# Mixture-of-experts block: expert sums kept in four PSUM banks, one pair of banks for the up-projection, the gather taken from the residual, one more weight row loaded early

## The edit

`acc` keeps the residual throughout and is gathered from directly; the copy eviction (`take_hg`) does the rearrangement. Banks 0 to 3 hold the sums of all experts: they are opened and loaded with the residual in the third expert, and `scatter` adds into them. The up-projection of every expert but the second uses banks 4 and 5, the down-projection one bank (6), and bank 7 serves the gather and all transposes. The space of `h2` takes row 6 of the first expert, loaded during the mixers, so that the third expert's rows 6 and 7 are both loaded early. The last experts are summed in another order.

```diff
-        h2 = sb("h2", [P, TT, D])
+        hx = sb("hx", [P, 2048])
...
+        def z_bank(base, e):
+            return 2 if isinstance(base, int) and isinstance(e, int) and e == 1 else 4
...
             sp.wait_ge(proj_done, 5)
-            sp.dma_start(w1r[:, 6, :], w1_v[0, 1, 1, :, 0:2048]).then_inc(w1_in[3], 16)
-            sp.dma_start(w1r[:, 7, :], w1_v[2, 1, 1, :, 2048:4096]).then_inc(w1_in[3], 16)
+            load_w1(2, 3, 3)
...
             load_w1(0, 2, 2)
+            sp.dma_start(hx[:, :], w1_v[0, 1, 1, :, 0:2048]).then_inc(w1_in[3], 16)
             sp.wait_ge(half_mm, 1)
...
                 by_row(2, 0, range(6))
-                if isinstance(base, int):
-                    sp.wait_ge(w1_used, 7)
-                    sp.dma_start(w1r[:, 6, :], w1_v[2, 1, 1, :, 0:2048]).then_inc(w1_in[3], 16)
-                else:
+                if not isinstance(base, int):
                     next_w1(base, 2, 0, range(3, 4))
...
                 act.wait_ge(gathered, base + e)
-                nc.scalar.activation(hg, ps[:, 6, :], ACT.Copy).then_inc(hg_sb, 1)
+                nc.scalar.activation(hg.rearrange("p (j q) -> p j q", j=4), ps[:, 7, :].rearrange("p (q j) -> p j q", j=4),
+                                     ACT.Copy).then_inc(hg_sb, 1)
...
-            def add_back(hb, j, t):
-
-                for c in range(2):
-                    sl = acc[:, t, 512 * c:512 * c + 512]
-                    if c == 0:
-                        dve.wait_ge(scattered, 2 * hb + 2 * j + t + 1)
-                    ins = v.tensor_tensor(sl, ps[:, 4 + c, :], sl, ALU.add)
-                ins.then_inc(added[t], 1)
...
             def z_bias(base, e, par, free=True):
                 if free:
-                    pe.wait_ge(z_read, base + e - 1)
+                    pe.wait_ge(z_read, base + e)
...
-                        mm(ps[64 * c:64 * c + 64, 2 * par + n, :], sel_z[:, par, :], cols_z, start=True, stop=False)
+                        mm(ps[64 * c:64 * c + 64, z_bank(base, e) + n, :], sel_z[:, par, :], cols_z, start=True, stop=False)
...
                     for c in range(2):
-                        ins = mm(ps[64 * c:64 * c + 64, 6, :], onehotP[:, par, t, :],
-                                 h2[:, t, :].rearrange("p (j c q) -> p c j q", j=4, c=2)[:, c],
+                        ins = mm(ps[64 * c:64 * c + 64, 7, :], onehotP[:, par, t, :], acc[:, t, 512 * c:512 * c + 512],
                                  start=(t == 0), stop=(t == TT - 1))
...
-                        ins = mm(ps[at:at + 64, 4 + c, :], actT[:, k % 4, 64 * (k // 4):64 * (k // 4) + 64],
+                        ins = mm(ps[at:at + 64, 6, :], actT[:, k % 4, 64 * (k // 4):64 * (k // 4) + 64],
...
                 for c in range(2):
-                    ins = mm(ps[:, 4 + c, :], gT[:, c, P * t:P * t + P], ysb[:, c, :], start=not with_bias, stop=True)
-                ins.then_inc(scattered, 1)
+                    ins = mm(ps[:, 2 * t + c, :], gT[:, c, P * t:P * t + P], ysb[:, c, :], start=False, stop=False)
...
                 pe.wait_ge(gated_ready, base + 2 * j + 2)
-                pe.wait_ge(hg_sb, base + (NE - 1 if isinstance(j, int) and j == NE // 2 - 1 else 2 * j + 2))
+                pe.wait_ge(actT_sb, base + 2 * j + 1)
...
+                if last:
+                    pe.wait_ge(y_sb, base + e - 1)
+                    pe.wait_ge(gT_sb, hb + m)
+                    for t in range(TT):
+                        add_expert(t, 0, gT)
...
-                down_late(1, 4, actT_last, range(8), {0: 2, 4: 3, 6: 4, 7: 5}, hb, bank=6)
-                pe.wait_ge(gT_sb, hb + NE // 2)
+                down_late(1, 4, actT_last, range(4), {0: 2}, hb, 5)
                 pe.wait_ge(y_sb, base + e)
                 pe.wait_ge(y_dve, 3 * rb + 2)
-                add_expert(0, 0, gT_last).then_inc(part_sum, 1)
-                pe.wait_ge(part_sum, 4 * rb + 3)
+                for t in range(TT):
+                    add_expert(t, 0, gT_last)
+                down_late(1, 4, actT_last, range(4, 8), {4: 3, 6: 4, 7: 5}, hb, 5)
                 pe.wait_ge(y_sb, base + e + 1)
                 pe.wait_ge(y_dve, 3 * rb + 3)
-                add_expert(0, 1, gT_last, stop=True).then_inc(part_sum, 1)
-                add_pair(1, gT_last, stop=True).then_inc(scattered, 4)
+                for t in range(TT):
+                    add_expert(t, 1, gT_last, stop=True).then_inc(total[t], 1)
```

More of the change, by code:

```diff
@@ L229, in hybrid_block @@
         act_tr = sem("act_tr"); actT_sb = sem("actT_sb"); y_sb = sem("y_sb")
-        gT_tr = sem("gT_tr"); gT_sb = sem("gT_sb"); scattered = sem("scattered"); added = [sem(f"added{t}") for t in range(TT)]
+        gT_tr = sem("gT_tr"); gT_sb = sem("gT_sb"); total = [sem(f"total{t}") for t in range(TT)]
         shifted = sem("shifted")
-        y_dve = sem("y_dve"); part_sum = sem("part_sum"); based = sem("based"); fin_sq = sem("fin_sq"); fin_inv = sem("fin_inv"); fin_root = sem("fin_root"); res_ready = sem("res_ready")
+        y_dve = sem("y_dve"); opened = sem("opened"); based = sem("based"); fin_sq = sem("fin_sq"); fin_inv = sem("fin_inv"); fin_root = sem("fin_root"); res_ready = sem("res_ready")
         last_dma = sem("last_dma")
+        def z_bank(base, e):
+            return 2 if isinstance(base, int) and isinstance(e, int) and e == 1 else 4
         block = ctx.enter_context(nc.Block())
@@ L579, in _ @@
             for i in range(2):
-                nc.scalar.activation(hg[:, 256 * i:256 * i + 256], ps[:, 4, 256 * i:256 * i + 256], ACT.Copy).then_inc(first_copied, 1)
+                nc.scalar.activation(hg[:, 256 * i:256 * i + 256].rearrange("p (j q) -> p j q", j=2),
+                                     ps[:, 0, :].rearrange("p (q j) -> p j q", j=4)[:, 2 * i:2 * i + 2], ACT.Copy).then_inc(first_copied, 1)
             nc.scalar.activation(spare[:, 0:1], spare[:, 1:2], ACT.Sigmoid)
@@ L601, in take_y, with take_y_half @@
                 lo = 64 * par
-                nc.scalar.activation(ysb[lo:lo + 64, 0, :], ps[lo:lo + 64, 4, :], ACT.Copy)
+                nc.scalar.activation(ysb[lo:lo + 64, 0, :], ps[lo:lo + 64, 6, :], ACT.Copy)
                 hi = 64 - lo
-                nc.scalar.activation(ysb[hi:hi + 64, 1, :], ps[hi:hi + 64, 5, :], ACT.Copy).then_inc(y_sb, 1)
-            def take_y_half(base, e, par, bank=4):
+                nc.scalar.activation(ysb[hi:hi + 64, 1, :], ps[hi:hi + 64, 6, :], ACT.Copy).then_inc(y_sb, 1)
+            def take_y_half(base, e, par, bank):
                 act.wait_ge(w2_used, 4 * base + 4 * (e + 1))
@@ L637, in final @@
                 sigmoid(base, NE - 1)
-                take_y_half(base, NE - 3, 1)
+                take_y_half(base, NE - 3, 1, 6)
                 take_act(base, NE - 1, actT_last)
                 nc.scalar.activation(spare[:, 0:1], spare[:, 1:2], ACT.Sqrt)
-                take_y_half(base, NE - 2, 0)
-                take_y_half(base, NE - 1, 1, bank=6)
+                take_y_half(base, NE - 2, 0, 4)
+                take_y_half(base, NE - 1, 1, 5)
             def sweep(base, hb, start=False):
@@ L671, in _ @@
             root(0)
-            act.wait_ge(scattered, n * NE)
+            act.wait_ge(total[1], n)
             act.wait_ge(fin_inv, 1)
@@ L912, in count_sweeps @@
                 dve.wait_ge(count_mm, 1)
-                link(v.tensor_reduce(st[0:1, 76:77], ps[0:1, 5, 0:NE], AX.X, ALU.max))
+                link(v.tensor_reduce(st[0:1, 76:77], ps[0:1, 1, 0:NE], AX.X, ALU.max))
                 for i in range(1, SWEEPS):
@@ L958, in gated_one_hot, with swiglu @@
                 ins.then_inc(gated_ready, 1)
-            def swiglu(base, e, zb, free=True, lin=lin):
+            def swiglu(base, e, zb=4, free=True, lin=lin):
                 z = ps[:, zb:zb + 2, :].rearrange("p b n -> p (b n)").rearrange("p (q j a) -> p q j a", j=4, a=2)
@@ L973, in swiglu, with base_sum, step @@
                 v.tensor_tensor(lin, lin, sig, ALU.mult).then_inc(act_ready, 1)
-            def add_back(hb, j, t):
-                for c in range(2):
-                    sl = acc[:, t, 512 * c:512 * c + 512]
-                    if c == 0:
-                        dve.wait_ge(scattered, 2 * hb + 2 * j + t + 1)
-                    ins = v.tensor_tensor(sl, ps[:, 4 + c, :], sl, ALU.add)
-                ins.then_inc(added[t], 1)
-            def step(base, hb, m, par, first=False):
+            def base_sum(t):
+                dve.wait_ge(opened, t + 1)
+                v.tensor_copy(ps[:, 2 * t:2 * t + 2, :].rearrange("p b n -> p (b n)"), acc[:, t, :]).then_inc(based, 1)
+            def step(base, hb, m, par, first=False, residual=False):
                 e = 2 * m + par
@@ L987, in step @@
                 if not (first and par == 0):
-                    swiglu(base, e - 1, 2 * (1 - par), free=not (first and par == 1))
-                if par == 1 and not first:
-                    add_back(hb, m - 1, 0)
```

(130 more changed lines are left out.)

33 lines of the change are left out of this document (11 added, 22 removed).

## The program it belongs to

```python
mixed = jnp.concatenate([out_a, out_b], axis=-1)
x = x + jnp.einsum('bsm,md->bsd', mixed, w_out[layer])
h2 = rms_norm(x, norm2_gain[layer])
...
logits = (jnp.einsum('bsd,de->bse', h, w_router) + b_router).astype(jnp.float32)
top_val, top_idx = lax.top_k(logits, TOP_K)
...
for e in range(N_EXPERTS):                       # 32
    z = jnp.einsum('bsd,df->bsf', h, w1[e]) + b1[e]      # 1024 -> 2048
    glu = jnp.minimum(z[..., 0::2], SWIGLU_LIMIT)
    lin = jnp.clip(z[..., 1::2], -SWIGLU_LIMIT, SWIGLU_LIMIT)
    act = glu * jax.nn.sigmoid(SWIGLU_ALPHA * glu) * (lin + 1.0)
    out = out + combine[..., e:e + 1] * (jnp.einsum('bsf,fd->bsd', act, w2[e]) + b2[e])   # 1024 -> 1024
...
x = x + out
return rms_norm(x, final_gain)
```

## Where the time went without the edit

| | |
|---|---|
| median of three runs | 1082.01 us (1081.59, 1082.01, 1085.42) |
| span of the profiled execution | 1080.7 us, TensorE clock 0.986 granted |
| TensorE busy | 1039.1 us, 96% |
| VectorE, ScalarE busy | 302.9 us (28%), 157.1 us (15%) |
| read from HBM | 426.80 MB, 397 GB/s over the span |
| up-projection (L1361) | 2040 matmuls; TensorE idle before them 22.4 us, of it 22.0 for weights |
| down-projection (L1389) | 960 matmuls; idle before them 7.3 us, for weights |
| `add_back` (L981) | 56 on VectorE, 686 ns each |
| reading z (L967, L968) | 1048 and 1060 ns |

### One profiled run, no edit

One profiled execution on the slowest core, in us unless ns is written; L12 is line 12 of the kernel. 1 busy time (PEld: TensorE's weight loads), 2 busy tenths in 40 slices (PEclk: granted clock), 3 DMA queues, 4 the chain that ended last, 5 costly groups with the idle time before them and its releaser, 6 DMA issues.

```text
span 1080.7 us, 11540 instructions
## 1 busy us (share of the span) xinstructions
PE 1039.1 (96%) x4616; PEld 400.2 (37%) x4616; DVE 302.9 (28%) x704; ACT 157.1 (15%) x282; POOL 22.5 (2%) x29
## 2 busy tenths in 40 slices
PE   8999999999999999899998999898989899999997
PEld 7458454333333333233333333233333233333332
DVE  2455622422222222132221222221323222221231
ACT  1231333110101111101010111011101101111112
POOL 1212000000000000000000000000000000000000
PEclk9999999999999999999998999999999999999999
DMA  9886947999999999999999999999999999999995
GB/s 326 241 245 268 379 176 317 384 432 412 431 431 431 431 428 432 434 429 431 428 429 431 435 430 428 434 433 432 429 433 433 432 429 434 432 432 431 425 429 230
DMA packets 33050, 429.79 MB, mean 398 GB/s; under 512 B 4892, under 2 KB 6336, under 8 KB 16352
## 3 DMA queue, kind: packets, MB, share of 16 engines
q1 hardware_dynamic: 31104, 426.03, 93.6%
q10 hardware_dynamic: 1216, 1.70, 1.1%
q0 software_dynamic: 704, 1.71, 0.6%
HBM read 426.80 MB, written 2.62 MB: 397 GB/s over the span
## 4 chain that ended last, share of the span: by engine, by line
PE 70%; DMA 27%; DVE 1%; SPq 1%; issue 1%; ACT 0%; DVEq 0%
PE ps L1361 31%; DMA w1r<-w_mlp 22%; PE ps L1389 13%; PE ps L1430 5%; PE ps L1110 4%; PE ps L1339 3%; PE ps L1098 3%; DMA w2r<-w_mlp 2%; DMA w1r<-w_out 1%; PE ps L1157 1%; PE ps L1263 1%; PE ps L1232 1%; PE ps L1403 1%; DMA w1r<-w_in 1%; PE ps L1347 1%; PE ps L1369 1%
## 5 line engine op out<-in xcount | busy, mean ns | idle before, releaser
L1361 PE MATMUL ps<-w1r,arena 128*64 128x512 f32 x2040 | 484.9, 611 | 22.4 <-DMA w1r<-w_mlp 22.0
L1361 PEld LDWEIGHTS ps<-w1r,arena 128*64 128x64 f32 x2040 | 141.8, 139 | 285.8 <-issue 279.6
L1389 PE MATMUL ps<-w2r,arena 128*64 128x512 f32 x960 | 212.0, 593 | 7.3 <-DMA w2r<-w_mlp 7.3
L1389 PEld LDWEIGHTS ps<-w2r,arena 128*64 128x64 f32 x960 | 68.0, 137 | 147.1 <-issue 131.4
L981 DVE TENSOR_TENSOR acc<-ps,acc 128x512 f32<-128x512 f32 x56 | 36.1, 686 | 175.1 <-PE ps L1430 175.1
L973 DVE TENSOR_TENSOR arena<-arena 128x512 f32<-128x512 f32 x32 | 22.2, 692 | 163.5 <-ACT arena L593 163.4
L935 DVE TENSOR_TENSOR arena<-ps,cols 128x512 f32<-128x512 f32 x31 | 21.4, 692 | 139.3 <-PE ps L1347 139.3
L597 ACT ACTIVATE arena<-ps 128x512 f32<-128x512 f32 x31 | 18.5, 597 | 288.4 <-PE ps L1369 288.3
L1339 PE MATMUL ps<-h,arena 128*64 128x512 f32 x248 | 58.7, 592 | 0.0
L602 ACT ACTIVATE arena<-ps 64x512 f32<-64x512 f32 x29 | 17.2, 592 | 269.5 <-PE ps L1389 269.5
L1430 PE MATMUL ps<-arena 128*128 128x512 f32 x112 | 55.5, 618 | 0.0
(11 more groups left out here) (257 smaller groups left out, 579.4 us busy)
## 6 DMA issues: line engine op xcount, KB each, us to landing
w1r<-w_mlp SPq DMA_DIRECT2D x54, 4096.0 KB, 30.9
w2r<-w_mlp SPq DMA_DIRECT2D x32, 2048.0 KB, 18.7
w2r<-w_mlp SPq DMA_DIRECT2D x14, 4096.0 KB, 20.8
w1r<-w_mlp SPq DMA_DIRECT2D x17, 2048.0 KB, 10.3
w1r<-w_in SPq DMA_DIRECT2D x7, 2048.0 KB, 17.1
w1r<-w_mlp SPq DMA_DIRECT2D x12, 1024.0 KB, 8.3
w1r<-w_out SPq DMA_DIRECT2D x2, 2048.0 KB, 13.7
rel_table<-arena ACTq DMA_DIRECT2D x1, 1536.0 KB
```

Source lines behind the costliest of these rows:

```text
L1361: ins = mm(ps[64 * c:64 * c + 64, 2 * par + n, :], hgT[:, par, k % 4, 64 * (k // 4):64 * (k // 4) + 64], cols_z, start=False, stop=(k == 7))
L1389: ins = mm(ps[at:at + 64, 4 + c, :], actT[:, k % 4, 64 * (k // 4):64 * (k // 4) + 64], w2r[:, k // 2, col:col + 512], start=(k == 0), stop ...
```

## Timing with the edit

About level: a run takes 0.31% more time than it did.

The changed kernel is slower: 1085.55 us against 1082.23 us for the kernel before (medians of 19 runs each), ratio 1.0031 with a 95% interval of 1.0024 to 1.0037. The profiled execution of it is the slowest of the 19, 1088.63 us with a span of 1086.8 us: in its first 60 us the granted TensorE clock averages 0.97 (1.00 before; it is 0.50 from about 14.7 to 17.6 us), and the third expert starts 1.34 us later than in the profile before. Times of the later stages are therefore compared from the start of the third expert, 214.38 us before and 215.72 us after.

What follows compares the result with a forecast made beforehand. The prediction took the weight stream, about 431 GB/s, to set the pace from about 205 us. From 1082.0 us it took 1 us for the early row and 2 us at the end: 1079.0 us, range 1074.5 to 1082.8.

Steps and rivals of the forecast that it cites:

- TensorE thus has 1.5 us of slack per expert: Experts from about 205 us: weights take 29.2 us per expert, TensorE 27.7 us, so removed add-backs and waits buy nothing.
- the forecast's own 29.2 us each: Weight stream: time to transfer one expert's 12.58 MB at about 431 GB/s.
- the early row: Before 145 us: 1 MB (2.44 us of stream) loaded into less busy transfer engines; about 1 us gain counted on.
- The end: After the down-projections: no wait for bases and one expert's sum ahead of the last four rows; 2 us less.
- the wait that was to go: Summing at the end: the 0.85 us wait for the bases would no longer be needed.
- the last weights land just before their use: End of the kernel: late landing of the last weights limits the gain there to 2 us.
- The rival named in the prediction: Up-projections: shared banks stall TensorE by a 2.1 us read per expert, about 1097 us; chance of slower 0.07.
- the removal of the add-backs: Experts from about 205 us: dropping 56 add-backs of 686 ns on VectorE and their waits buys nothing.

## Looking back

### Why the prediction was wrong

The prediction was 1079.0 us, 3 us faster; measured were 3.3 us slower, 1085.55 us against 1082.23 us. Its sum was 1 us less for a weight row loaded early and 2 us less at the end. In their place the runs show about 2.2 us more for the opening of the sum banks, which the sum did not have, about 1.2 us more at the end, and no gain that shows from the row.

**The main cause is the place of the opening.** The four PSUM banks that now hold the sums from the third expert on must be opened by four bf16 products, about 1 us of TensorE work, and they stand ahead of the third expert's fourth row. The use of that row lets the weight queue issue its next 4 MB load. In the kernel before the queue had just enough left there, and the transfers went on at 419 GB/s from 225 to 230 us; after the change the load is issued 1.1 us later, the rate in that stretch falls to 324 GB/s, and by 305 us the stream is 0.40 MB behind the kernel before. With the opening and the loading of the residual left out, the kernel took 1083.37 us, 2.2 us less, two thirds of the loss; with the same work moved to the fourth expert it took 1083.72 us; and four idle products at that place made the kernel before 1.2 us slower (1083.97 against 1082.77 us). One pair of runs does not fit: with VectorE's block for further sweeps left out, leaving out the opening too took off only 0.4 us (1084.50 against 1084.88 us). The runs of the former spread over 4.4 us, so the price of 2.2 us is uncertain; that the place is what costs is shown by the other three.

**The step that failed: "TensorE thus has 1.5 us of slack per expert".** The forecast took the stream to set the pace from about 205 us on, and so gave small TensorE work in the experts no price; the opening does not occur in its sum. The slack is real from 500 us on, where TensorE idles 6% of the time. From 205 to 400 us it had none in the kernel before, where it was busy without a gap:

```profile
220.00:230.00 10.00, 10.00 (x50) 3.50 (x48) 1.58 (x5) 1.19 (x2) 0.00 (x0) 1.00 1.03 428
...
250.00:300.00 50.00, 50.00 (x236) 17.11 (x234) 12.82 (x27) 6.06 (x11) 0.00 (x0) 1.00 1.01 427
300.00:400.00 100.00, 100.00 (x458) 34.20 (x456) 26.77 (x55) 11.15 (x19) 0.00 (x0) 1.00 1.00 430
```

From the fifth to the eleventh expert a pair took 53.3 us, less than the 58.4 us that the weights of two experts need by the forecast's own 29.2 us each; TensorE set the pace there, and only from the twenty-first expert on did pairs take 58.3 us. The sign was on record in the kernel before: the queue's issues at 185.03, 191.77 and 198.64 us wait for TensorE's rows one after another, and the forecast used that only for the early row. A high busy share of the transfer engines did not show that enough was queued either: from 205 to 210 us it was 0.99 at 374 GB/s, short of the 431 GB/s of the middle.

**The early row: about 1 us of its 2.44 us was counted on, and none came.** It moved 1.03 MB ahead, and 190 to 195 us then shows a hole in the transfers, 282 GB/s for 360. Without the opening, 0.41 MB of lead was left at 305 us, 0.95 us at 431 GB/s and so the size that was forecast; but by the thirtieth expert of that profile nothing of it is seen (0.08 us later than in the kernel before), and its median is not below that of the kernel before. With the opening not even the lead was left: the changed kernel took 1085.55 us, and 1085.97 us with the row loaded as before.

**The end: 2 us less was forecast, and it became 1.2 us longer.** From the start of the last even expert to the end of the sums TensorE took 64.3 us before (1009.32 to 1073.62 us) and 64.5 us after (1013.15 to 1077.66 us). Less summing remains behind the last products, but the wait that was to go is still there (TensorE idles 0.29 us for VectorE's eviction ahead of the sums at 1056.30 us, as at 1052.52 us before). The last four rows now stand behind another expert's sums, and what those sums used to cover is exposed: 0.88 us for the last eviction, and then 1.04 us from the end of the sums (1077.66 us) to the first result (1078.70 us), where it was 0.04 us before. In that second gap VectorE passes the conditional block for further sweeps: 2.82 us without an issue from its branch to the next instruction. The Trainium skill, in "Runtime: NRT & Kernel Launch", section "Instruction fetch mechanics", says that a taken branch to code outside the fetched window must have that code loaded before it can go on. The trace agrees as far as it goes: VectorE stands still for 2.82 us behind the branch, and in that time the DMA engines move three packets on the profile's instruction queues, one more than at the same place with the block left out; for which engine they are the profile does not say. With the block left out, the first result came 0.1 us after the sums. What that is worth in time is not settled: 1084.88 us against 1085.55 us, with overlapping intervals, and 1084.50 us when the opening went too, where 1082.2 to 1083.5 us was expected.

**Where TensorE did gain, the weights came last.** Without the opening it waited 1.29 us for the last down-projection rows, where it waited 0.33 us with it. So the forecast's remark that the last weights land just before their use was right, and is one reason why less work there bought nothing.

**The rival named in the prediction did not happen.** Sharing one pair of banks for the up-projection stalls nothing: with the opening left out, every expert from the fourth to the eleventh, where TensorE sets the pace, starts within 0.01 us of the kernel before, counted from the third. The up-projections' waits for weights stayed at 23.2 us (22.0 before), and only 0.3 us of their idle time is put down to anything else, as before. No gain from the removal of the add-backs shows, as the forecast said; no run took it by itself.

**What stays open.** Between the eleventh and the thirtieth expert the lag in the changed kernel grows from 1.12 to 2.35 us, and with the row loaded as before to 2.49 us, while with VectorE's block left out it stays at 1.13 us, though that block stands behind all experts. Each is one profile; whether this is chance in the order of landings was not tried. Open as well is why the two omissions do not add in the times.

### What to carry to other kernels

A saturated weight stream did not protect small TensorE work here where the queue held hardly more than the work's length: look at each issue for whether it waited on a buffer, and at the GB/s beside the busy share, above all in the first experts. Read slack from the stretch in which the new work stands, not from the middle of the kernel. Put one-time work (opening banks, loading a base) behind the release that paces the queue, or where several loads are already queued; here, some 27 us later, it cost 0.35 us more than leaving it out, within the noise. Before work at the end is shortened, see what it covers: an eviction or a branch that was hidden becomes the new end.

### What had not been expected

VectorE needed 2.82 us from a branch over a large block to its next instruction, with no work of its own in between. About 1 us of TensorE work in the third expert was worth 1.2 us in the kernel before and about 2 us in the changed one; that the queue was emptier there may be the reason, but was not shown. And a stretch of 6.5 us at a granted clock of 0.50 (1.2 GHz) turned up around the start of the first expert in one profiled run, after stretches at 1.00 in which TensorE was nearly always busy (3.30 of 3.50 us just before); that run's second and third expert started 2.16 us later than in the profile before. The profile of the changed kernel has another, from about 14.7 to 17.6 us, behind a stretch in which TensorE was busy 0.90 of 1.60 us.
